# Attention groups taken in pairs, two setup stores no longer waited for in setup, straddling values by DMA, and semaphore clearings spread over engines

### What does this kernel compute?

```python
def sliding_window_gqa_sinks(q, k, v, sinks):          # branch A: 16 query heads, 4 key/value heads of 64
    kb = chunk_band(k, 1); vb = chunk_band(v, 1)       # own and previous chunk of 64
    scores = jnp.einsum('bnqhgd,bnkhd->bnhgqk', qc, kb) * (HEAD_DIM ** -0.5)
    m = jnp.maximum(jnp.max(scores, axis=-1, keepdims=True), sink)
    p = jnp.exp(scores - m)
    probs = p / (jnp.sum(p, axis=-1, keepdims=True) + jnp.exp(sink - m))
    out = jnp.einsum('bnhgqk,bnkhd->bnqhgd', probs, vb)
...
def chunked_relpos_attention(q, k, v, rel_bias, positions):   # branch B: 8 heads of 64
    bias = jnp.take(rel_bias, rel, axis=0)
    scores = jnp.einsum('bnqhd,bnkhd->bnqkh', qc, kb) * (HEAD_DIM ** -0.5) + bias
    probs = jax.nn.softmax(scores, axis=-2)
    out = jnp.einsum('bnqkh,bnkhd->bnqhd', probs, vb)
...
def memory_cross_attention(q, mk, mv):                 # branch M: 4 heads of 128, 256 memory tokens
    probs = jax.nn.softmax(jnp.einsum('bshd,bmhd->bhsm', q, mk) * (M_HEAD_DIM ** -0.5), axis=-1)
    out = jnp.einsum('bhsm,bmhd->bshd', probs, mv)
...
def hybrid_layer(x, mem, ...):
    qa, ka, va, qb, kb, vb, qm, gate_pre = jnp.split(x @ w_in, offsets, axis=-1)
    mk, mv = jnp.split(mem @ w_mem_kv, 2, axis=-1)
    merged = (gates[:, :, 0] * (ya @ w_br_a) + gates[:, :, 1] * (yb @ w_br_b) + gates[:, :, 2] * (ym @ w_br_m))
    x = layer_norm(ALPHA * x + merged @ w_out, ln1_g, ln1_b)
    x = layer_norm(ALPHA * x + peer_ffn(x, w_query, sub_keys, u_tab, v_tab), ln2_g, ln2_b)
```

### Which lines change?

It has five parts.

1. In the setup, the first memory weights are loaded ahead of the positions. The store of the bias rows is issued after the first store of memory keys and values instead of ahead of it, and the block doesn't wait for the three stores: `project` waits for them on SyncE, after its last weight load. The two tiles that they read get addresses that `project` doesn't use.
2. `project` no longer computes the 64-token-shifted values `va_mid` of branch A (three of seven token tiles of that product); `attend` copies them from `va` by two transfers.
3. `attend` takes two groups (of the same branch and tile) at a time: their products alternate group by group, the two share one output bank, and one pair of copies takes both out. The ring of probabilities has six places instead of four; the score banks stay four. On TensorE the values of a pair now come before the turning of the next one.
4. The semaphores that only the stages ahead of `retrieve` use are cleared by SyncE inside `retrieve`.
5. The 33 others are cleared by five engines in turn, where GpSimd alone cleared all.

In the diff, the lines that fall away inside the attention's functions are left out; they stand in the kernel above.

```diff
+RETRIEVAL_SEMS = ("row_free", "diag_full", "chosen", "ret_chain", "gap_ready", "gate_exp", "z_ready", "th_ready", "w_ready",
+                  "acc_free", "var2_ready", "rstd2_ready", "gb2_in", "wq_full0", "wq_full1", "wq1_full", "q_full0", "q_full1",
+                  "q_in_sbuf0", "q_in_sbuf1", "s_full0", "s_full1", "s_out0", "s_out1", "ln1_scaled", "ln1_gained",
+                  "x1_ready", "xT_turned", "xT_copied", "o_out", "ln1_done", "rstd1_done")
...
-            kv_sb = tmp("kv_sb", [P, L, 2, UNIT])
+            tmp("below_stores", [P, 42 * 256])
+            kv_sb = tmp("kv_sb", [P, L, 2, UNIT])
...
                     sp.dma_start(mem_sb[:, :, :], mem_t).then_inc(s_mem, 16)
+                    sp.dma_start(wm[:, 0, 0], w_mem[0, :, :, 0:MH * P]).then_inc(wm_in[0][0], 16)
                     sp.dma_start(pos_b[:, :], pos_in.to_broadcast((P, T))).then_inc(s_small, 16)
-                    sp.dma_start(wm[:, 0, 0], w_mem[0, :, :, 0:MH * P]).then_inc(wm_in[0][0], 16)
+                    sp.dma_start(rel_sb[:, :], relT).then_inc(s_rel, 16)
                     sp.dma_start(x[:, :, :], x_t).then_inc(s_x, 16)
                     sp.dma_start(gb[:, :, :], ln_in[None, :, :].to_broadcast((P, 2, D))).then_inc(s_gb, 16)
-                    sp.dma_start(rel_sb[:, :], relT).then_inc(s_rel, 16)
...
-                    sp.wait_ge(ext_done, 2)
-                    sp.dma_start(bias_d[0].rearrange("b (r e) -> b r e", r=P),
-                                 ext_sb[:, :].unsqueeze(1).to_broadcast((L * BH, P, EXT))).then_inc(s_ext, 16)
                     for l in range(L):
                         sp.wait_ge(kv_taken, KV_JOBS * (l + 1))
                         sp.dma_start(kv_d[l], kv_sb[:, l]).then_inc(kv_stored, 16)
+                        if l == 0:
+                            sp.wait_ge(ext_done, 2)
+                            sp.dma_start(bias_d[0].rearrange("b (r e) -> b r e", r=P),
+                                         ext_sb[:, :].unsqueeze(1).to_broadcast((L * BH, P, EXT))).then_inc(s_ext, 16)
                     sp.wait_ge(s_small, 48)
-                    sp.wait_ge(s_ext, 16)
-                    sp.wait_ge(kv_stored, 16 * L)
...
+            before = [s for name, s in layer_sems.items() if name not in RETRIEVAL_SEMS] if layer < L - 1 else []
...
             if layer < L - 1:
-                for s in layer_sems.values():
-                    nc.gpsimd.sem_clear(s)
+                engines = (nc.gpsimd, nc.vector, nc.scalar, nc.tensor, nc.sync)
+                for n, name in enumerate(RETRIEVAL_SEMS):
+                    engines[n % len(engines)].sem_clear(layer_sems[name])
                 nc.all_engine_barrier()
...
         outs = [(vb[:, t, :], VB_W, 4 + t) for t in range(NT)]
         outs += [(va[:, t, :], VA_W, t) for t in range(NT)]
-        outs += [(va_mid[:, w, :], VA_W, NT + w) for w in range(NT - 1)]
...
+                sp.wait_ge(kv_stored, 16 * L)
+                sp.wait_ge(rows_stored, 16)
...
-                starts = [t * P for t in range(NT)] + [CHUNK + w * P for w in range(NT - 1)]
+                starts = [t * P for t in range(NT)]
...
-    RING = 4
+    PAIRS = N // 2
+    BANKS, RING = 4, 6
...
+                sp.dma_start(va_mid[0:CHUNK, :, :], va[CHUNK:P, 0:NT - 1, :]).then_inc(mid_in, 16)
+                sp.dma_start(va_mid[CHUNK:P, :, :], va[0:CHUNK, 1:NT, :]).then_inc(mid_in, 16)
...
+                def score_one(n, j):
                     kind, t, g = groups[n]
...
+                    bank = bank3(S[n % BANKS], kind, t)
+                    o = (g % 2) * HD
                     if kind == "A":
...
+                        for half in range(2):
+                            q0 = t * P + half * CHUNK
+                            k0 = max(0, q0 - CHUNK)
+                            mm = pe.matmul(bank[half * CHUNK:(half + 1) * CHUNK, j, :],
+                                           projT[o:o + HD, QA_T + (g // 2) * 4 + j, q0:q0 + CHUNK],
+                                           projT[o:o + HD, KA_T + g // 2, k0:k0 + P], start=True, stop=True)
+                        return mm
+                    if kind == "B":
+                        return pe.matmul(bank[:, 0, :], projT[o:o + HD, QB_T + g // 2, t * P:(t + 1) * P],
+                                         projT[o:o + HD, KB_T + g // 2, 0:(t + 1) * P], start=True, stop=True)
+                    return pe.matmul(bank[:, j, :], projT[:, QM_T + g + j, t * P:(t + 1) * P],
+                                     mkT[:, g + j, :], start=True, stop=True)
+                def score(pair):
+                    kind, t, _ = groups[2 * pair]
+                    if 2 * pair >= BANKS:
+                        pe.wait_ge(expd, 2 * pair + 2 - BANKS)
+                    for j in range(heads_in[kind]):
+                        for n in (2 * pair, 2 * pair + 1):
+                            mm = score_one(n, j)
+                            if j == heads_in[kind] - 1:
+                                mm.then_inc(scored, 1)
                 def turn(n):
                     kind, t, g = groups[n]
                         mm = pe.transpose(PT[n % 2][:, b * P:(b + 1) * P], probs[:, n % RING, b * P:(b + 1) * P], ident[:, :])
                     mm.then_inc(turned, 1)
...
+                def value(pair):
+                    kind, t, _ = groups[2 * pair]
+                    pe.wait_ge(turned_out, 2 * pair + 2)
+                    if pair >= 2:
+                        pe.wait_ge(y_out, pair - 1)
+                    y = Y[pair % 2]
                     if kind == "A":
...
+                        if t == 1:
+                            pe.wait_ge(mid_in, 32)
                         for j in range(4):
                             for half in range(2):
                                 v = va_mid[:, t - 1] if half == 0 and t > 0 else va[:, t]
                                 q = j * P + half * CHUNK
...
+                                for n in (2 * pair, 2 * pair + 1):
+                                    g = groups[n][2]
+                                    mm = pe.matmul(y[(n % 2) * HD:(n % 2 + 1) * HD, q:q + CHUNK], v[:, g * HD:(g + 1) * HD],
+                                                   probsT[:, n % 2, q:q + CHUNK], start=True, stop=True)
                     elif kind == "B":
...
                         for b in range(t + 1):
...
+                            for n in (2 * pair, 2 * pair + 1):
+                                g = groups[n][2]
+                                mm = pe.matmul(y[(n % 2) * HD:(n % 2 + 1) * HD, 0:P], vb[:, b, g * HD:(g + 1) * HD],
+                                               probsT[:, n % 2, b * P:(b + 1) * P], start=(b == 0), stop=(b == t))
                     else:
...
+                        for n in (2 * pair, 2 * pair + 1):
+                            g = groups[n][2]
+                            for j in range(2):
+                                for b in range(MEM // P):
+                                    mm = pe.matmul(y[:, (g + j) * P:(g + j + 1) * P], mv[:, b, (g + j) * P:(g + j + 1) * P],
+                                                   probsT[:, n % 2, j * MEM + b * P:j * MEM + (b + 1) * P],
+                                                   start=(b == 0), stop=(b == MEM // P - 1))
                     mm.then_inc(y_full, 1)
...
+                for pair in range(PAIRS + 3):
+                    if pair < PAIRS:
+                        score(pair)
+                    if pair >= 3:
+                        value(pair - 3)
+                    if 2 <= pair < PAIRS + 2:
+                        turn(2 * (pair - 2))
+                        turn(2 * (pair - 2) + 1)
...
+                def y_copy(pair):
+                    kind, t, g = groups[2 * pair]
+                    dve.wait_ge(y_full, pair + 1)
+                    f, h = {"A": ((g // 2) * 4, 4), "B": (8 + g // 2, 1), "M": (12, MH)}[kind]
+                    y, q = Y[pair % 2][:, 0:h * P].rearrange("p (j q) -> p j q", j=h), slice(t * P, (t + 1) * P)
+                    step(nc.vector.tensor_copy(y_hi[:, f:f + h, q], y))
+                    nc.vector.tensor_tensor(y_lo[:, f:f + h, q], y, y_hi[:, f:f + h, q].bitcast(F32),
                                             ALU.subtract).then_inc(y_out, 1)
...
+                for pair in range(PAIRS + 4):
+                    for n in (2 * pair, 2 * pair + 1):
+                        if pair < PAIRS:
+                            statistics(n)
+                        if 1 <= pair < PAIRS + 1:
+                            inverse(n - 2)
+                    if pair >= 4:
+                        y_copy(pair - 4)
...
-                        act.wait_ge(y_full, n - 1)
+                        act.wait_ge(y_full, n // 2)
...
-                for i in range(N + RING - 1):
-                    if i < N:
-                        exponentials(i)
-                    if i >= RING - 1:
-                        out(i - RING + 1)
+                for pair in range(PAIRS + 2):
```

(78 more changed lines are left out.)

3 lines of the change are left out of this document (removed).

### What does the profiler show before the change?

How to read it: one execution, slowest core, us unless ns; L and a number is a source line. 1 busy time by engine, 2 the same in 40 slices (tenths; PEclk the granted TensorE clock), 3 DMA queues, 4 the chain that set the end, 5 groups by cost and what they waited for, 6 DMA issues and landing times. The chain is left out here.

```text
span 4079.9 us, 37783 instructions
## 1 busy us (share of the span) xinstructions
PE 3454.6 (85%) x11368; PEld 1935.9 (47%) x11368; DVE 2521.3 (62%) x6616; ACT 849.3 (21%) x2383; POOL 1710.4 (42%) x1326
## 2 busy tenths in 40 slices
PE   6999999899877777777779899989997778787776
PEld 4776787444433333333348768864443333333332
DVE  3317332777777777787631563256778777777774
ACT  1225322111111111111112443211111111111111
POOL 0333343444444544444424234444444444544452
PEclk8999999999989989999989999989999998999998
DMA  8221222899999999999922202249999999999996
GB/s 204 87 78 37 78 93 100 330 406 408 421 421 422 421 413 421 415 407 421 421 102 93 68 30 95 93 189 395 407 415 421 421 421 416 422 417 419 408 418 289
DMA packets 193476, 1218.16 MB, mean 299 GB/s; under 512 B 20496, under 2 KB 26656, under 8 KB 61344
## 3 DMA queue, kind: packets, MB, share of 16 engines
q0 software_dynamic: 147456, 1073.81, 63.8%
q1 hardware_dynamic: 45856, 142.42, 10.9%
HBM read 1206.71 MB, written 9.44 MB: 298 GB/s over the span
## 5 line engine op out<-in xcount | busy, mean ns | idle before, releaser
L1234 POOL DMA_INDIRECT uv_ring<-uv_tab,idx_all x1024 | 1218.9, 1190 | 1413.0 <-PE psum L1520 1307.2
L1350 DVE CUSTOM_DVE_ANT_0 uv_ring<-uv_ring,x 128x1024 f32<-128x1024 f32 x1024 | 1235.1, 1223 | 581.7 <-DMA uv_ring<-uv_tab,idx_all 580.9
L1519 PE MATMUL psum<-uv_ring,diag 128*128 128x512 f32 x2048 | 1144.4, 642 | 459.0 <-ACT diag L1481 458.9
L1520 PE MATMUL psum<-uv_ring,diag 128*128 128x512 f32 x2048 | 1108.7, 624 | 0.0
L1519 PEld LDWEIGHTS psum<-uv_ring,diag 128*128 128x128 f32 x2048 | 395.6, 203 | 1034.8 <-ACT diag L1481 627.9
L1520 PEld LDWEIGHTS psum<-uv_ring,diag 128*128 128x128 f32 x2048 | 413.4, 202 | 537.0 <-issue 537.0
L1481 ACT ACTIVATE diag<-ident,weight 128x128 f32<-128x128 f32 x1024 | 340.9, 392 | 509.1 <-PE psum L1520 255.5
L1473 ACT ACTIVATE th<-z_in 128x4 f32<-128x4 f32 x256 | 52.2, 204 | 1550.0 <-DVE z_in L1355 1550.0
L537 POOL TENSOR_TENSOR w_lo<-raw_mw,w_hi 128x1024 fp32r<-128x1024 f32 x96 | 229.7, 2392 | 319.9 <-POOLq L536 319.9
L1499 PE MATMUL psum<-xT,wq 128*128 128x512 f32 (+2 forms) x576 | 250.6, 554 | 13.6 <-DMA wq<-w_q 10.3
L537 POOL TENSOR_TENSOR y_lo<-raw_w,y_hi 128x1024 fp32r<-128x1024 f32 x56 | 136.3, 2435 | 250.7 <-POOLq L536 250.7
(11 more groups left out here) (210 smaller groups left out, 3831.5 us busy)
## 6 DMA issues: line engine op xcount, KB each, us to landing
raw_mw<-w_merge SPq DMA_DIRECT2D x96, 512.0 KB, 3.4
raw_w<-w_proj SPq DMA_DIRECT2D x56, 512.0 KB, 3.4
wq<-w_q SPq DMA_DIRECT2D x36, 576.0 KB, 8.0
uv_ring<-uv_tab,idx_all POOLq DMA_INDIRECT x1024, 16.9
wm<-w_mem SPq DMA_DIRECT2D x4, 2048.0 KB, 21.5
bias_rows<-ext_sb SPq DMA_DIRECT2D x1, 5120.0 KB, 54.5
bias_odd<-bias_rows SPq DMA_DIRECT2D x2, 2048.0 KB, 8.1
bias_even<-bias_rows SPq DMA_DIRECT2D x2, 1536.0 KB, 6.9
```

Source lines behind the costliest of these rows:

```text
L1234: nc.gpsimd.indirect_dma_start(ring[:, slot, :], None, uv_rows, bass.IndirectOffsetOnAxis(ap=idx_all[:, unit, k:k + 1], axis=0)).then_inc( ...
L1350: done = mark(nc.vector.tensor_tensor_reduce(u, u, tokens, 1.0, 0.0, ALU.mult, ALU.add, z[:, g % 2, k:k + 1]))
L1519: pe.matmul(acc(tile, 0), d, v[:, 0:512], start=False, stop=last)
L1520: pe.matmul(acc(tile, 1), d, v[:, 512:1024], start=False, stop=last).then_inc(row_free, 1)
```

### How long did it take before?

| | us |
|---|---|
| median of three runs | 4093.04 |
| profiled execution | 4081.67 (span 4079.9) |
| setup, up to the first work of `project` | 0 to 99.2 |
| `project`, first layer and second | 99.2 to 282; 2091.4 to 2273 |
| `attend` | 282.5 to 429.4; 2273 to 2420 |
| `merge` | 429.4 to 709.6; 2420 to 2699.8 |
| `retrieve` | 709.6 to 2079.9; 2699.8 to 4072.9 |

### What was predicted before the run?

The prediction took TensorE to set the pace where the change acts, in the attention. Its terms, 48 (attention) + 17 (projection) + 8 (change of layer) - 1 (setup) = 72 us saved, gave 4021 us, range 3990 to 4054.

### Faster or slower?

Run time went down by 2.2%.

The changed kernel takes 3997.65 us (median of four runs, 3994.9 to 4000.97) where the kernel before took 4090.62 us on the same chip (4084.96 to 4094.86). The ratio is 0.9775, with a 95% interval of 0.9759 to 0.979. The predicted 4021 us lay 23 us too high, inside the range and 8 us from its lower end.

The account below looks back on a forecast made before the run.

Parts of the forecast that it names:

- Attention: In `attend`: pairs of groups whose products overlap on TensorE save 24 us per layer, 48 in all.
- TensorE sets the pace: In the attention before the change: TensorE is busy for 131 of 146.5 us, with VectorE behind it at 109.
- the overlap of its products: In the attention: a bit over a third of 97.5 us goes, so TensorE loses about 35 us per layer.
- waits for GpSimd's normalisation: In the attention: these waits, already 29.3 us on the weight loads, take back part of TensorE's saving.
- VectorE's halved copies: In the attention: copies halved for A and B, some 17 of VectorE's 109 us, leaving it near at some 92.
- Projection: In `project`: 72 products of 256 columns per layer go, 8.6 us per layer, 17 in all; the DMA copy is hidden.
- Change of layer: Between the layers: most of the 11.6 us gap is the clearing of semaphores; 8 us taken as gain.
- Setup: Setup block ends some 20 us sooner, but first weights queue behind the bias store: 1 to 2 us lost.
- The rival for slower: In the attention: waiting for both groups doubles TensorE's waits for GpSimd, nothing overlaps, 4150 us; chance of slower 0.03.

### Why was the prediction right in its range and wrong about the cause?

**The main cause.** Some three quarters of the gain come from taking attention groups in pairs. With single groups put back in the changed kernel it took 4068.3 us instead of 3997.7. Set against the kernel before on the same chip, that is a gain of 26 us instead of 93. Per layer the attention went from 146.9 to 114.6 and 111.7 us. Within it, halving VectorE's copies is the largest single effect: with the copies made group by group again the kernel took 4028.2 us, and the attentions were 16.5 and 18.0 us longer. The overlap of the two groups on TensorE comes second: with the products issued group after group and all scores on one half of TensorE's rows the kernel took 4013.2 us, and the attentions were 9.0 and 9.5 us longer. The runs were on different chips, on which the kernel before took 4086.4 to 4094.3 us, so times of two kernels compare to a few us only.

**Attention, predicted 24 us per layer; measured 32.3 and 35.2.** The prediction said that TensorE sets the pace and that the overlap of its products takes 35 us off it, of which waits for GpSimd's normalisation take part back. VectorE's halved copies had no term in the sum. TensorE lost 45 us of busy time per layer, VectorE 20 against 17 predicted. For the kernel before, TensorE's pace is not contradicted: it was busy for 131 of 146.5 us. The step that failed is to carry this pace over to the changed kernel, so that all of the gain is TensorE's. Putting 25 us of the overlapped time back on TensorE lengthened the attention by 9 us. Putting 22 us of copies back on VectorE lengthened it by 16.5. The waits for GpSimd, which were to take back 11 us, nearly vanished instead. So the overlap got too much of the credit, and the copies, the longer queue and the order by pairs got none. That the time still fell inside the range is in part luck.

**The queue of six places, which the prediction left out.** The prediction feared that waiting for both groups of a pair would double TensorE's waits for GpSimd. With four places for the probabilities instead of six, and nothing else changed, another wait appears. VectorE waited 74.4 us in the first attention for the turning of the pair before last, the attention took 179.1 us and the kernel 4128.1 us, slower than before (4086.4 us on that chip). So the change with the diff's other lines and without this one number would have been a loss. With six places and the later turning, the wait of the turnings for GpSimd fell from 29.3 to 1.8 us. Depth is a condition and not the gain itself: single groups with six places and one more group of delay took 4060.2 us, 28 us less than the kernel before on the same chip, and with four places 26 us less.

**What the parts add up to.** Read from the first layer's attention: single groups 153.4 us; deeper by one group 148.2; by pairs, but with all scores on one row half, no alternation and copies by group, 139.3; with halved copies 123.6; with overlap too 114.6. The granted clock in these five was 0.88, 0.89, 0.85, 0.93 and 0.93, so the first steps hold differences of the clock too. The 9 us between the second and the third step belong to the order by pairs. It makes fewer and longer bursts: B's values keep TensorE busy for 16.6 us there instead of 25.4, and in the kernel with halved copies a burst of twelve of their instructions took 1.14 us where a burst of six took 0.87 before the change. That this gives the 9 us is argued and was not isolated. In the second layer the same step is 3.8 us (142.7 to 138.9), so its size is uncertain.

**Projection, predicted 17 us; measured 9.2 and 7.2, together 16.4.** The 72 products of 256 columns per layer had left at 0.12 us each in the trace before, 8.6 us per layer. Nothing waited for the copies that replaced them: ahead of the value products on the straddling values TensorE idles 3.2 us in all, ended by ScalarE and VectorE and never by a transfer.

**Change of layer, predicted 8 us; measured 6.0.** The prediction put most of the 11.6 us gap between the layers down to the clearing of semaphores. Between the last work and the first of the next layer 5.5 us are left of 11.5. How much of them the 32 semaphores of the diff's list (32, not 33), cleared by five engines, still take, no run shows.

**Setup, predicted 1 us lost; measured 1.5 us gained, within the spread.** The prediction said that the first weights would wait in the queue behind the bias rows and so gain nothing from the 25 us by which the block ends sooner. The queueing held. The sign did not in the profiled execution, since the bias store was issued at 41.1 us and I had its start at 46 (43 plus 3 for the store ahead). The first product starts at 106.1 us there and at up to 109.2 in other executions with this setup, against 107.7 in the kernel before, so neither a gain nor a loss is shown. With the three waits back in the setup the first product came at 113.3 us and the kernel took 3999.5 us, not distinguishable from 3997.7. The Trainium skill, "DMA: Bandwidth & Descriptors", section "Queues, rings and completion order", says that each DMA engine takes the descriptors of a ring in ring order, though a later one may finish its write earlier. By that rule the weights start behind the bias rows, and the trace agrees (issued at 74.07 us, rounded from 101.84 us).

**The rival for slower** (waits for GpSimd doubled, 4150 us) did not come true for the changed kernel: the waits of the turnings fell from 29.3 to 1.8 us. It came close in its time, by another wait, with four places (4128.1 us).

### What carries over to other kernels?

When two engines are both busy for much of a pipelined stage, their busy shares don't tell which one paces it; put the work back on each in turn, as here, where 25 us on TensorE cost 9 us and 22 us on VectorE cost 16.5. When items are taken in pairs, count the buffers anew: a ring that held four single items holds two pairs, and the stage that needs the slot then waits for the whole way around (179 instead of 115 us). A transfer that is no longer waited for still stands in its queue ahead of the next stage's first load, so look at what is issued behind it before counting the wait as a gain.

### What did the runs show of the hardware?

Products of two groups on different column halves of TensorE overlapped fully when they alternated. In the timelines, the 16 instructions of one group's value products (branch A) took 1.12 us before the change, and the 32 of a pair took 1.15 us after it:

```profile
299.97 1.12 PE L815 MATMUL psum<-probsT,va 128*64 128x64 f32 x16
```

```profile
287.79 1.15 PE L841 MATMUL psum<-probsT,va 128*64 128x64 f32 x32 [0.43 <-ACT probsT L967]
```

The Trainium skill, "TensorEngine Tiling (Array Packing)", section "Key Properties", says that different tiles can run weight loads and products in parallel; the two rows agree. On different row halves the same was seen for B's scores: with the products issued group after group they took 13.6 us on two halves and 23.5 us when both groups sat on one half.

I had not expected that TensorE's clock would differ this much between the schedules. The granted clock was 0.93 in the changed kernel's first attention, 0.88 with single groups put back (153.4 us, against 146.9 us at 0.94 in the kernel before with the same products), and with four places it was 0.76:

```profile
273.93:453.05 179.12, 111.90 (x1008) 84.92 (x1008) 89.97 (x281) 75.71 (x297) 47.85 (x56) 0.76 0.10 33
```

There the turnings alone take 36.2 us of TensorE time instead of 27.5, for the same 176 instructions. With single groups the clock was at its lower level (0.50, which is 1.2 of 2.4 GHz) from 287 to 299 us. In the 12 us before, the start of the attention, TensorE had been busy for 6.44:

```profile
275.00:287.00 12.00, 6.44 (x84) 5.32 (x84) 7.61 (x31) 8.61 (x41) 2.36 (x3) 0.73 0.60 167
287.00:299.00 12.00, 12.00 (x75) 9.75 (x74) 6.06 (x16) 2.85 (x10) 2.59 (x4) 0.50 0.00 0
299.00:311.00 12.00, 11.40 (x47) 6.73 (x48) 8.44 (x30) 4.38 (x20) 2.39 (x6) 0.63 0.31 98
```

So of the 38.8 us by which single groups are longer than pairs, up to 6.5 are probably clock and not schedule (no run isolates it), and the comparison with the kernel before (32.3 us) is the fairer one for the pairing as such.
